# A decoder layer of four mixers: VectorE's transposes of the gating mixer one tile earlier, ScalarE's moves spread over three tiles

### What is the reference?

```python
proj = rmsnorm(x, norm_mix_g) @ w_in            # 2048 -> 4096: eight strips of 512
a_val, a_gate, p, c_h, c_b, c_c, d_u, d_v = jnp.split(proj, 8, axis=-1)
# A: GLU -> causal depthwise convolution, 31 taps -> layernorm -> silu
# B: pooled means minus the token -> a matrix per group -> scale
# C: c_b * conv3(c_c * c_h)
# D, the gating mixer, in chunks of 128 positions, 4 groups of 128 channels:
vn = layernorm(d_v, sgu_ln_g, sgu_ln_b)
z  = einsum('gij,bnjgc->bnigc', tril(sgu_w), vn) + sgu_b
yd = d_u * z
x  = x + rmsnorm_per_mixer([ya, yb, yc, yd]) @ w_out
x  = x + (silu(xn @ w_gate) * (xn @ w_up)) @ w_down     # xn = rmsnorm(x), 5632 hidden
y  = rmsnorm(x, final_norm_g)
```

### What was edited?

At step 42 VectorE makes two convolution steps in place of five, then waits for vn and transposes it, and makes mixer B's low parts behind that. Before, the transposes stood at the end of step 43. The three steps go to 44, 46 and 47, one each. ScalarE moves one quarter in each of the steps 44, 45 and 46; before, two in 44 and one in 45. (NQ is 4.)

```diff
-         39: 2, 40: 1, 41: 2, 42: 5, 43: 3, 44: 2, 45: 3, 46: 2, 47: 2, 48: 1, 49: 5, 50: 1, 51: 6, 53: 5, 54: 3,
+         39: 2, 40: 1, 41: 2, 42: 2, 43: 3, 44: 3, 45: 3, 46: 3, 47: 3, 48: 1, 49: 5, 50: 1, 51: 6, 53: 5, 54: 3,
...
-                if t in (44, 45):
+                if 44 <= t < 43 + NQ:
                     act.wait_ge(vt_turned, 2)
-                    for q in (0, 1) if t == 44 else (2,):
-                        for r in range(NQ):
-                            ins = act.activation(*quad(r, q), ACT.Copy)
-                        ins.then_inc(vt_moved, 1)
+                    for r in range(NQ):
+                        ins = act.activation(*quad(r, t - 44), ACT.Copy)
+                    ins.then_inc(vt_moved, 1)
...
                 if t == 42:
-                    mixer_lo(MIX_B, T2)
-                if t == 43:
                     dve.wait_ge(vn_ready, NG)
                     for c in range(2):
                         dve.transpose(turned[:, :, c * NG:c * NG + NG, :].rearrange("p r b i -> p b r i"),
                                       T0[:, :, c * P:(c + 1) * P].rearrange("p b (r j) -> p b r j", r=NQ)).then_inc(vt_turned, 1)
+                    mixer_lo(MIX_B, T2)
```

### What does the profiler show before the change?

The page is one execution under the profiler, slowest core; times in us unless marked ns, Lnnn a source line. Parts: engine busy times, 40 slices in busy tenths (PEclk is TensorE's granted clock), DMA queues, the critical chain, the costliest instruction groups (busy, mean ns, idle before and its releaser), DMA issues.

```text
span 1176.4 us, 22028 instructions
## 1 busy us (share of the span) xinstructions
PE 1163.5 (99%) x8708; PEld 1162.1 (99%) x8708; DVE 761.6 (65%) x1152; ACT 508.3 (43%) x645; POOL 20.8 (2%) x57
## 2 busy tenths in 40 slices
PE   9999999999999999999999999999999999999996
PEld 9999999999999999999999999999999999999996
DVE  6799999987875644754646456465565465645655
ACT  8544555456643334333343343333333333334345
POOL 0000020000000000000000000000000000000003
PEclk9999999999999999999999999999999999999998
DMA  9665555554555555545555555555554555555542
GB/s 335 204 190 161 159 153 150 178 178 163 155 170 173 162 165 162 165 144 188 160 162 164 168 165 161 161 160 170 167 161 143 181 166 169 161 160 162 167 153 82
DMA packets 105241, 197.08 MB, mean 168 GB/s; under 512 B 7792, under 2 KB 10992, under 8 KB 105200
## 3 DMA queue, kind: packets, MB, share of 16 engines
q1 hardware_dynamic: 102512, 194.34, 54.1%
q10 hardware_dynamic: 2688, 2.18, 0.6%
HBM read 193.00 MB, written 3.49 MB: 167 GB/s over the span
## 4 chain that ended last, share of the span: by engine, by line
PE 94%; DVE 4%; ACT 1%; issue 1%; DMA 0%; DVEq 0%; ACTq 0%
PE bank L1252 31%; PE bank L1254 30%; PE bank L1253 30%; DVE wl L741 1%; DVE work L822 1%; PE bank L1287 1%; PE bank L1295 1%; PE bank L1291 1%; ACT vt L634 0%; DMA x_sb<-in_x 0%; DVE x_sb L1209 0%; ACT wh L484 0%; DVE ml_sb L814 0%; DVE work L807 0%; DVE work L785 0%
## 5 line engine op out<-in xcount | busy, mean ns | idle before, releaser
L741 DVE TENSOR_TENSOR wl<-raw,wh 128x1024 fp32r<-128x1024 f32 x358 | 435.9, 1223 | 360.4 <-ACT wh L484 360.1
L484 ACT ACTIVATE wh<-raw 128x1024 fp32r<-128x1024 f32 x358 | 378.4, 1060 | 578.2 <-PE bank L1254 576.9
L1252 PE MATMUL bank<-xh_sb,wh 128*128 128x288 f32 x1872 | 554.3, 296 | 0.8 <-DVE work L924 0.8
L1253 PE MATMUL bank<-xl_sb,wh 128*128 128x288 f32 x1872 | 552.2, 295 | 0.0
L1254 PE MATMUL bank<-xh_sb,wl 128*128 128x288 f32 x1872 | 550.4, 294 | 0.0
L1254 PEld LDWEIGHTS bank<-xh_sb,wl 128*128 128x128 f32 x1872 | 352.6, 188 | 0.0
L1252 PEld LDWEIGHTS bank<-xh_sb,wh 128*128 128x128 f32 x1872 | 350.6, 187 | 1.0 <-DVE work L924 1.0
L1253 PEld LDWEIGHTS bank<-xl_sb,wh 128*128 128x128 f32 x1872 | 351.3, 188 | 0.0
L1252 PE MATMUL bank<-mh_sb,wh 128*128 128x288 f32 x960 | 284.2, 296 | 0.0
L1253 PE MATMUL bank<-ml_sb,wh 128*128 128x288 f32 x960 | 283.2, 295 | 0.0
L1254 PE MATMUL bank<-mh_sb,wl 128*128 128x288 f32 x960 | 282.2, 294 | 0.0
(11 more groups left out here) (171 smaller groups left out, 358.7 us busy)
## 6 DMA issues: line engine op xcount, KB each, us to landing
raw<-in_w_gate SPq DMA_DIRECT2D x88, 512.0 KB, 3.7
raw<-in_w_up SPq DMA_DIRECT2D x88, 512.0 KB, 3.6
raw<-in_w_down SPq DMA_DIRECT2D x88, 512.0 KB, 3.9
raw<-in_w_in SPq DMA_DIRECT2D x62, 512.0 KB, 4.1
raw<-in_w_out SPq DMA_DIRECT2D x32, 512.0 KB, 4.4
x_sb<-in_x SPq DMA_DIRECT2D x7, 288.0 KB, 6.8
out_y<-x_sb SPq DMA_DIRECT2D x7, 288.0 KB, 2.7
raw<-in_w_in ACTq DMA_DIRECT2D x4, 256.0 KB, 5.3
```

Of the source, the lines that this page charges most:

```text
L484: act.activation(slot(wh, t), slot(raw, t), ACT.Copy).then_inc(hi_ready, 1)
L741: dve.tensor_tensor(slot(wl, t), slot(raw, t), slot(wh, t).bitcast(F32), ALU.subtract).then_inc(lo_ready, 1)
L1252: pe.matmul(banks[n][:, 0:T], W_H[:, k, cols], hi_, start=(first and k == 0), stop=False)
L1253: pe.matmul(banks[n][:, 0:T], W_H[:, k, cols], lo_, start=False, stop=False)
```

### How long did it take before?

| | |
|---|---|
| time, median of 3 runs | 1178.2 us (1178.01 to 1178.56) |
| the profiled execution | 1178.15 us, span 1176.4 us |
| granted TensorE clock, mean | 0.997 |
| PE (TensorE) busy | 1163.5 us, 99%, 8708 matmuls |
| DVE (VectorE) busy | 761.6 us, 65% |
| ACT (ScalarE) busy | 508.3 us, 43% |
| POOL (GpSimd) busy | 20.8 us, 2% |
| chain that ended last | PE 94%, DVE 4%, ACT 1%, issue 1% |
| L741 DVE, low part of a tile | 1223 ns each |
| L484 ACT, high part of a tile | 1060 ns each |

### What was expected?

The prediction took TensorE to bound the kernel, so only its waits could be won: 0.8 + 0.2 = 1.0 us, and 1178.2 - 1.0 = 1177.2 us. The range was 1176.7 to 1178.2 us.

### Did it help?

The changed kernel takes 1176.55 us, the median of 22 runs (1176.20 to 1177.12), against 1178.16 us for the kernel before (22 runs, 1177.54 to 1178.82).

What follows compares the result with a forecast made beforehand.

Steps and rivals of the forecast that it cites:

- The bottleneck: Whole kernel: TensorE sets the time, busy 1163.5 of 1176.4 us; only what makes it stand still can be won.
- The chain: VectorE's late transposes delay ScalarE's moves, weight copies, strip 5; transposes go from 154.16 to about 148.6, strip 5 near 162.
- The other two parts: ScalarE's 1.70 us moves fill gaps beside 1.06 us weight copies; VectorE gets three 0.4 us convolution steps where idle.
- The size: Both TensorE waits near the change go, a gain of 0.8 + 0.2 = 1.0 us.
- the two waits: TensorE stands 0.8 us in tile 48 for a bank, 0.2 us ahead of the mixer's matmuls for ScalarE's last move.
- No other wait of TensorE from here: From the change to the last normalisation, the profile page shows no TensorE wait besides the two.
- the gain lasts to the end: With no later TensorE wait shown, the 1.0 us should last to the kernel's end, giving 1177.2 us.
- The way to slower: Tile 46's low half late, later ones too: some 3 us lost, 1181 us; chance 0.02 of over 0.2% slower.
- The range: Whole kernel: 1177.2 us expected, between 1176.7 and 1178.2 us.
- within 0.2%: Whole kernel's time stays within 0.2% of before, chance 0.95; 0.03 faster, 0.02 slower by more.

### Why the prediction missed, and what in it was right

**The bottleneck, right.** It said that TensorE sets the time and that only its standing still can be won. With the change the chain that ended last goes from 94% to 98% TensorE, and in every kernel tried the time follows TensorE's gaps within 0.3 us.

**The chain, right.** It said that late transposes on VectorE delay ScalarE's moves, these a weight copy, this VectorE's taking of strip 5, and this the bank for tile 48. The transposes went from 154.16 to 148.32 with 0.33 us of standing ahead of them (at most 0.4 was said), and the taking of strip 5 from 164.76 to 161.57. The main cause of the measured gain is this earlier transpose: put ahead of mixer B's low parts alone, with the old convolution steps and the old moves, it gave 1176.72 us, against 1176.55 for the full change and 1178.10 for the kernel before, and left TensorE no listed wait around the change.

**The other two parts, given a role that they didn't need.** The prediction let ScalarE's moves, spread over three tiles, fill gaps in which it waited, and the three later convolution steps gaps of VectorE. Without the early transposes the steps alone gave 1177.65 us and the spread moves alone 1177.74 us, some 0.4 us each, which is within the error of the times; by the starts of TensorE's matmuls they gave 0.66 and 0.58 of 1.65 us. Beside the early transposes they add nothing that these runs can tell (0.17 us in medians, and the same 20.97 us for the 160 matmuls around the change).

**The size, wrong: the step that failed is the price of a wait.** The sum took the two waits as the list of waits has them, 0.8 + 0.2 = 1.0 us: one for the bank that tile 48 needs, one ahead of the mixer's matmuls behind tile 47. That list counts from the modelled end of the last matmul, whose row is 0.29 us long, though the next one normally starts 0.13 us behind its start. It leaves out 0.16 us of each wait, and some 0.1 us more by which the first matmul behind a wait holds up the second. By the starts of the matmuls the wait in tile 48 cost 1.01 us and not 0.8, the one ahead of the mixer's matmuls 0.49 and not 0.2, and a third behind tile 49, in no list, 0.16: 1.66 us, beside the measured 1.61. Ten waits for a bank, made in the main loop by giving VectorE additions that nothing uses ahead of its taking of a strip, show the same: 0.89 us each in the list and 1.15 from start to start, and a time 11.0 us longer where the list gives 8.7.

**"No other wait of TensorE from here", wrong by that third place.** The mixer's second eight matmuls, behind tile 49, wanted a bank that VectorE frees when it adds the mixer's bias, at the end of the same chain. With the convolution steps alone moved the place grew to 0.55 us, and was listed as a wait of 0.3 us for that addition. That the gain lasts to the end held: behind these tiles TensorE's matmuls start at the same distances in both kernels.

**The way to slower, rightly left aside.** It named one: the new wait and the low parts moved behind the transposes could make the low half of tile 46 late. That half ended at 152.48, and TensorE began on the tile at 154.69.

**The range.** It was 1176.7 to 1178.2 us. Its low end, 1176.7, left 0.5 us under the forecast, about the scatter of single runs. An error in the price of a wait, some 0.3 us for each of them, wasn't in it. That the change would stay within 0.2% held: 0.14%.

### What carries over to other kernels?

Where TensorE is the limit, price its waits by the distance of matmul starts on either side of the gap less the usual distance, and not by listed idle time; look also for gaps of some 0.1 us that no wait is listed for. Of a chain of late work, move the first link first: here one block of code, moved up by one step, cleared three waits, and spreading the work behind it was worth nothing more. When one of its waits alone is cleared, another on the same chain takes its place: with ScalarE's moves alone spread, the wait in tile 48 went, and TensorE stood 1.07 us ahead of the mixer's matmuls in place of 0.49.

### What did the runs show that was not expected?

- A wait of TensorE for a bank costs 0.26 us more than its listed idle time: 1.15 against 0.89 us in each of ten waits, 1.01 against 0.75 in tile 48. The modelled end of the row accounts for 0.16 us of it. The other 0.1 us (0.23 to 0.24 us from the first matmul to the second in place of 0.13) is only seen; what makes it was not tried. It does not take a wait: in the changed kernel the first matmul of tile 50, right behind the mixer's and with no wait, is followed by the second after 0.22 us. In both places the weight load of the first matmul began late, 0.01 us ahead of it behind the wait in tile 48 (165.26 and 165.27) and 0.02 us in tile 50 (169.16 and 169.18), where 0.13 us is usual (164.09 and 164.22). The Trainium skill ("TensorE: Matmul & The Clock Gate", section "Step-by-step: what each phase is for") says that weight loads are pulled ahead of running matmuls, when the row groups do not conflict or the load goes to the background weight buffer. The rows are in keeping with a load that was not pulled ahead, but no run here tells it apart from other reasons.
- Whether the wait ahead of the mixer's matmuls is there varies from run to run. In the kernel with ten added waits, which is the kernel before up to here, ScalarE's last move ended at 161.52 and TensorE's last matmul of tile 47 began at 161.51: the mixer's began 0.14 us behind it, without a wait. In the profiled execution of the kernel before, the move ended at 161.71 and that matmul began at 161.25: the mixer's waited until 161.76. So the 1.66 us are those of one execution, and that they meet the 1.61 us between the medians this closely is in part luck.
